# Diff-attention's last norms and its output projection merged into one block by chunks of tokens, and the gate matmuls moved to the end of a step in the RWKV heads' norm

**Profiler page.** One profiled execution on the slowest core, in us unless ns is written; L12 is line 12 of the kernel. 1 busy time (PEld: TensorE's weight loads), 2 busy tenths in 40 slices (PEclk: granted clock), 3 DMA queues, 4 the chain that ended last, 5 costly groups with the idle time before them and its releaser, 6 DMA issues. The chain is left out here.

```text
span 3709.5 us, 65784 instructions
## 1 busy us (share of the span) xinstructions
PE 3383.9 (91%) x28998; PEld 2811.6 (76%) x28998; DVE 1197.2 (32%) x2052; ACT 868.5 (23%) x1570; POOL 459.7 (12%) x375
## 2 busy tenths in 40 slices
PE   5999687889999999979999699998779899999997
PEld 3667344569999999945555499998345699999997
DVE  1099653241111111343344333432212411112114
ACT  2001234232121111201345233231211321111112
POOL 0000110002222222100010111111000112222121
PEclk8999798899999999989999799998678899999998
DMA  2113352111111111022233422321300111111111
GB/s 79 52 49 86 124 161 101 34 34 50 48 42 50 39 51 50 28 65 60 70 130 107 102 47 46 61 47 36 122 0 0 40 40 53 38 54 46 38 52 67
DMA packets 174969, 222.33 MB, mean 60 GB/s; under 512 B 104771, under 2 KB 126020, under 8 KB 173796
## 3 DMA queue, kind: packets, MB, share of 16 engines
q1 hardware_dynamic: 162260, 174.42, 16.5%
q0 software_dynamic: 12432, 43.80, 3.3%
HBM read 180.63 MB, written 37.55 MB: 59 GB/s over the span
## 5 line engine op out<-in xcount | busy, mean ns | idle before, releaser
L2512 PE MATMUL f_out<-f_u_hi,f_weights_hi 128*128 128x352 f32 x2112 | 686.8, 325 | 26.0 <-POOL f_weights_lo L2487 24.8
L2513 PE MATMUL f_out<-f_u_lo,f_weights_hi 128*128 128x352 f32 x2112 | 679.8, 322 | 0.0
L2514 PE MATMUL f_out<-f_u_hi,f_weights_lo 128*128 128x352 f32 x2112 | 679.1, 322 | 0.0
L2487 POOL TENSOR_TENSOR f_weights_lo<-f_weights,f_weights_hi 128x1024 fp32r<-128x1024 f32 (+2 forms) x168 | 323.1, 1924 | 1740.3 <-ACT f_weights_hi L2534 1740.3
L1357 PE MATMUL rf_out<-rf_mixed,rf_weights 128*128 128x352 f32 (+2 forms) x1344 | 413.8, 467 | 23.7 <-DVE rf_mixed L1516 23.7
L2512 PEld LDWEIGHTS f_out<-f_u_hi,f_weights_hi 128*128 128x128 f32 x2112 | 398.2, 189 | 31.8 <-POOL f_weights_lo L2487 26.5
L2513 PEld LDWEIGHTS f_out<-f_u_lo,f_weights_hi 128*128 128x128 f32 x2112 | 399.2, 189 | 0.0
L2514 PEld LDWEIGHTS f_out<-f_u_hi,f_weights_lo 128*128 128x128 f32 x2112 | 398.1, 189 | 0.0
L1357 PEld LDWEIGHTS rf_out<-rf_mixed,rf_weights 128*128 128x128 f32 (+2 forms) x1344 | 246.9, 186 | 185.5 <-issue 49.4
L2595 DVE TENSOR_TENSOR f_product<-f_out,f_gate 128x352 f32<-128x352 f32 x132 | 69.1, 524 | 860.5 <-PE f_out L2514 857.8
L2512 PE MATMUL f_out<-f_inner_hi,f_weights_hi 128*128 128x352 f32 x1056 | 341.4, 323 | 4.0 <-DVE f_inner_lo L2606 4.0
(11 more groups left out here) (355 smaller groups left out, 4436.2 us busy)
## 6 DMA issues: line engine op xcount, KB each, us to landing
f_weights<-in_w_gu SPq DMA_DIRECT2D x88, 512.0 KB, 3.5
f_weights<-in_w_down SPq DMA_DIRECT2D x48, 256.0 KB, 2.6
rf_weights<-in_w_rkv SPq DMA_DIRECT2D x24, 512.0 KB, 3.6
f_weights<-in_w_down SPq DMA_DIRECT2D x32, 320.0 KB, 2.9
all_hT<-in_x SPq DMA_DIRECT2D x2, 4224.0 KB, 13.3
all_hT<-in_cache_k SPq DMA_DIRECT2D x32, 256.0 KB, 4.8
all_hT<-in_cache_k POOLq DMA_DIRECT2D x32, 256.0 KB, 4.2
all_hT<-in_cache_v SPq DMA_DIRECT2D x32, 256.0 KB, 4.0
```

The costliest lines, as they stand in the source:

```text
L2487: pool.tensor_tensor(lo[:, s, :w], raw[:, s, :w], hi[:, s, :w].bitcast(F32), ALU.subtract).then_inc(lo_ready, 1)
L2512: pe.matmul(out, hi[:, s, w], x_hi, start=(k == 0), stop=False)
L2513: pe.matmul(out, hi[:, s, w], x_lo, start=False, stop=False)
L2514: last = pe.matmul(out, lo[:, s, w], x_hi, start=False, stop=(k == parts - 1))
```

**Timings so far.**

| what | value |
|---|---|
| median of 3 runs | 3701.88 us (3701.42 to 3707.04) |
| the profiled execution | 3711.42 us |
| its span | 3709.5 us |
| PE busy (matmul records) | 3383.9 us, 91% of the span |
| DVE, ACT, POOL busy | 1197.2, 868.5, 459.7 us |
| mean granted TensorE clock | 0.942 of full |
| stages `fin` and `wo` | 618.8 to 799.6 us of the span |
| stage `hw` | 2616.2 to 2910.3 us |

**Computes.**

```
# layer 0: differential attention (4 heads of 128) beside a convolution module (512 channels)
o = attend(i, q, k, v, lam)
o = rmsnorm(o, p['subln'][i], SUBLN_EPS) * (1.0 - lam_init)          # per head of 128
...
y = layernorm(y + b.astype(y.dtype), ln_g, ln_b)                    # over the 512 channels
return jax.nn.silu(y), xp[:, -(CONV_WIDTH - 1):]
...
mix = jnp.concatenate([o.reshape(Bn, T, A_WIDTH), c], axis=-1) @ p['w_out_ab'][i]
...
h = h + mix
f = rmsnorm(h, p['norm_ffn'][l])
# layer 1: RWKV-7, 16 heads of 64
yn = ((ys - mean) * lax.rsqrt(var + GN_EPS)).reshape(B, T, D)        # per head
yn = yn * p['rwkv_lnx_g'][i].astype(F32) + p['rwkv_lnx_b'][i].astype(F32)
out = ((yn + bonus).astype(u.dtype) * g) @ p['rwkv_wo'][i]
```

**Change tried.**

1. `finish_mix` and `add_projection` become one block, stage `fw`. It works by chunks: norms of chunk 0, then for each chunk 8 projection tiles, between which the norms of the next chunk are placed. The weights (8 x 512 KB) are loaded whole at the block's start, ahead of the residual on the same queue (SP). The projection has two banks in place of six; the rest hold the sums. The order of the residual's squares is `BY_CHUNK`.
2. In `finish_heads` PE's call `gates(s - GATE)` moves from behind `mean_sum(s)` to the end of the step.

```
-                    if 0 <= s - GATE < UNITS_:
-                        gates(s - GATE)
                     if s >= LAG:
                         project(s - LAG)
                     if 0 <= s - 1 < UNITS_:
                         var_sum(s - 1)
+                    if 0 <= s - GATE < UNITS_:
+                        gates(s - GATE)
```

The core of the new block (the removed functions stand above):

```
+                for m in range(KD):
+                    sp.dma_start(w_out[:, m], A["w_out"][m]).then_inc(weights_in, 16)
                 sp.dma_start(hT[:], A["x"]).then_inc(reloaded, 16)
...
+                def project(w):
+                    n, m = divmod(w, KD)
+                    if w == 0:
+                        pe.wait_ge(weights_in, 16 * KD)
+                    if m == 0:
+                        pe.wait_ge(head_normed, AH * (n + 1))
+                        pe.wait_ge(gated, BT * (n + 1))
+                    if w >= 2:
+                        pe.wait_ge(added, w - 1)
...
+                means(0)
+                head_sums(0)
+                variances(0)
+                for w in range(NCH * KD):
+                    n, m = divmod(w, KD)
+                    project(w)
+                    if n + 1 < NCH:
+                        if m == 0:
+                            means(n + 1)
+                        if m == 1:
+                            head_sums(n + 1)
+                        if m == 2:
+                            variances(n + 1)
...
+                head_squares(0)
+                conv_squares(0)
+                logs(0)
+                roots(0)
+                gates(0)
+                for w in range(NCH * KD):
+                    n, m = divmod(w, KD)
+                    if n + 1 < NCH:
+                        if m == 0:
+                            head_squares(n + 1)
+                        if m == 1:
+                            conv_squares(n + 1)
+                        if m == 3:
+                            logs(n + 1)
+                            roots(n + 1)
+                        if m == 5:
+                            gates(n + 1)
+                    act.wait_ge(added, w + 1)
+                    norm.square(act, w)
...
+                shift(0)
+                centre(0)
+                normalize(0)
+                dve.wait_ge(reloaded, 16)
+                for w in range(NCH * KD):
+                    n, m = divmod(w, KD)
+                    if n + 1 < NCH:
+                        if m == 0:
+                            shift(n + 1)
+                        if m == 1:
+                            centre(n + 1)
+                        if m == 4:
+                            normalize(n + 1)
+                    dve.wait_ge(projected, w + 1)
+                    x = hT[:, m, chunk(n)]
+                    dve.tensor_tensor(x, out[w % 2][:, :TC], x, ALU.add).then_inc(added, 1)
+                    if w:
+                        norm.add(dve, w - 1)
```

More of the change, by code:

```diff
@@ L1111, in _, with means @@
-                pe.wait_ge(shifted, 2 * BT)
-                pe.wait_ge(taken, (AH - 1) * NCH)
-                for n in range(NCH):
-                    for c in range(BT):
[L1115 to L1124, removed]
+                def means(n):
+                    pe.wait_ge(shifted, BT * (n + 1))
+                    if n:
+                        pe.wait_ge(centred, BT * n)
+                    for c in range(BT):
+                        mm = pe.matmul(mean[:, :TC], K.ones, mixT[:, AH + c, chunk(n)], start=(c == 0), stop=(c == BT - 1))
+                    mm.then_inc(mean_done, 1)
@@ new lines, in project @@
+                def project(w):
[7 more added lines that the diff above has]
+                        pe.wait_ge(added, w - 1)
+                    for k in range(KD):
+                        mm = pe.matmul(out[w % 2][:, :TC], w_out[:, m, k * P:(k + 1) * P], mixT[:, k, chunk(n)],
+                                       start=(k == 0), stop=(k == KD - 1))
+                    mm.then_inc(projected, 1)
@@ L1126, in _ @@
+                norm.total_sum(pe, NCH - 1, heads[NCH - 1])
             @block.scalar
             def _(act):
[L1128 to L1135, removed]
-                    for n in range(NCH):
-                        act.activation(stat[:, h % 2, chunk(n)], banks[h % 2][n][:, :TC], ACT.Ln, scale=1.0 / P,
-                                       bias=K.ln_eps).then_inc(taken, 1)
-                    act.wait_ge(taken, (h + 1) * NCH)
-                    act.activation(stat[:, h % 2], stat[:, h % 2], ACT.Exp, scale=-0.5).then_inc(rooted, 1)
@@ new lines, in roots, with gates @@
+                def roots(n):
+                    for x in (AH, *range(AH)):
+                        act.wait_ge(logged, ALL * (n + 1))
+                        act.activation(stat[:, x], stat[:, x], ACT.Exp, scale=-0.5).then_inc(rooted, 1)
+                def gates(n):
+                    for c in range(BT):
+                        act.wait_ge(conv_normed, BT * n + c + 1)
+                        act.activation(mixT[:, AH + c, chunk(n)], mixT[:, AH + c, chunk(n)], ACT.Silu,
+                                       bias=cbt[:, c:c + 1], scale=cg[:, c:c + 1]).then_inc(gated, 1)
@@ L1164, in _ @@
-                for h in range(AH):
-                    if h == 0:
-                        dve.wait_ge(gain_ready, 1)
-                    dve.wait_ge(rooted, h + 1)
-                    dve.scalar_tensor_tensor(mixT[:, h], mixT[:, h], gain[:, 0:1], stat[:, h % 2],
-                                             ALU.mult, ALU.mult).then_inc(read, 1)
-                dve.wait_ge(summed, AH + 1)
-                for n in range(NCH):
-                    last = dve.tensor_scalar(mean[:, chunk(n)], banks[0][n][:, :TC], 1.0 / (BT * P), None, ALU.mult)
@@ L1183, in attention_layer @@
+                norm.add(dve, NCH * KD - 1)
 def attention_layer(nc, hT, rstd, K, cst, vec, A, O):
```

168 lines of the change are left out of this document (84 added, 84 removed).

**Forecast.** PE was taken as the bound, busy 91% of the span, so time lies only where it idles or runs at low clock. Savings of 24 and 59 us, together 83, off 3701.9 gave 3618.7 us; range 3600 to 3648.

**Effect.** Faster: a run takes 2.3% less time than it did.

The changed kernel takes 3617.48 us (median of 4 runs, 3616.68 to 3621.95) against 3701.97 for the kernel before (4 runs on the same chip, 3701.42 to 3707.04): ratio 0.9771, 95% interval 0.9754 to 0.9788, so 84.5 us less. The forecast was 3618.7. The profiled execution took 3616.70 us, its span is 3614.8, its mean granted clock 0.957 (before 0.942).

What follows compares the result with a forecast made beforehand.

Steps and rivals of the forecast that it cites:

- Part 1: `fin` and `wo` as one block `fw`: 156.8 us in place of 180.8, saving 24 us.
- The prologue: Start of `fw`, a chain through all engines for chunk 0 before the first projection tile: 18.6 us.
- rival D: Prologue of `fw`: a drain at each of three table switches, at twice 1.3 us, giving 3623 us; chance 2%.
- The wait for the residual: `fw`: the residual lands after 24 us, delaying chunk 1's shifts and means; 1 us, up to 4 in the range.
- Part 2: `hw` with gates at the step's end: saves 59 us, as 10.6 + 3 + 45.8.
- The early steps: `hw` steps without projection: 6.75 us in place of 8.08, eight of them 10.6 us, plus 3 us for one or two at full clock.
- The ten steps: `hw` steps with projection: 87.0 us against 132.8, two at 7.4 and eight at 8.6 us, plus 3.4 for start-up.
- The wait that takes the place: `hw` projecting steps: the projection waits for DVE's add behind the centring, 8 times, some 1.2 us each.
- Rival A: `hw`: the add's wait lowers the clock in each of 8 projecting steps, 27 us, giving 3646 us; chance 8%.
- Rival B: `hw`: the clock stays up without a projection too, eight steps take 4.5 not 6.75 us, giving 3604 us; chance 12%.
- Rival C: `fw`: the projection with two banks waits for adds and runs at low clock, 127 us more, giving 3746 us; chance 2%.
- E: `hw`: the moved gates gain nothing as DVE's chain starts later, only the `fw` block's gain is left, 3678 us; chance 3%.

Runs made afterwards that it cites:

- add_first: The changed kernel with DVE's add placed ahead of the centring in each step of `hw`; 3601.75 us, ratio 0.9740 to the kernel before.
- fill: The changed kernel with two unused matmuls added in each of 13 early `hw` steps without a projection; 3608.66 us, ratio 0.9735 to the kernel before.
- part2: The kernel before with only the gates moved to the step's end, its two stages `fin` and `wo` kept; 3643.94 us, ratio 0.9852.
- x_first: The changed kernel with the residual's load ahead of the weights' loads on the same queue in `fw`; 3622.45 us, ratio 0.9781 to the kernel before.
- serial: The changed kernel with `fw`'s norms of the next chunk after a chunk's last projection tile, without overlap; 3637.83 us, ratio 0.9812 to the kernel before.
- dve_only: The changed kernel with DVE's `hw` order add, norm, centring and the gates back behind the mean; 3575.71 us, ratio 0.9652 to the kernel before.
- before_dve: The kernel before with one edit, DVE's `hw` order add, norm, centring of the next unit; 3604.13 us, ratio 0.9735.

**Why the prediction was right, step by step.**

**Part 1, forecast 156.8 us, measured 156.0.** The prologue was given 18.6 us and took 19.1: up to the last square 8.2 (forecast 8.5), table and `Ln` 3.6 (3.7), table and `Exp` 3.3 (3.4), table and `Silu` 3.7 (3.0), the one part that was too small. The three table loads are 1.28 us with no gap that could be a drain, so rival D is refuted, and with it, for this kernel, what the Trainium skill ("ScalarE: Activation LUTs", section "What ACT_TABLE_LOAD costs") says of a drain per switch: here the measurement decides. The low clock at the start cost 1.7 us on the first tile (6.65 from its start to the add, against 4.9), not 3. The wait for the residual was given 1 us and cost PE none: it landed 23.1 us after the stage's start (forecast 24), and the shifts behind it ended 1.0 us before PE asked. The margin is thin: a few us more of transfer would be PE's. Then 23 tiles and 24 sums from add to add, 638.9 to 762.6: 123.7 us, where 108.9 + 14.2 = 123.1 stood. Two banks cost nothing: PE waits for `added` nowhere in `fw`. The tail took 6.6 (6.4). So the small excess of prologue, sums and tail was outweighed by 2.3 us that were set aside for the clock and the residual and not needed.

**Part 2, forecast 59 us, measured 57.7.** The early steps, from the stage's start to the mean of the first step with a projection, went from 76.5 to 63.4 us: 13.1, forecast 13.6. The loop is 6.91 and not 6.75 us, with 1.25 idle and not 1.1; one step ran at full clock (4.85) and one changed (5.99), so the "one or two" was right. The ten steps from there on went from 136.6 to 91.9. Here two slips cancel. Ten steps were priced at 87.0 and took 91.9: 8.87 and not 8.6 a step (2.2 us in eight), 3.4 for the two falls, less 0.7 for the start, which was dear in the forecast. And the 132.8 us that they were held against began at the first gate, not at the mean ahead of it, 3.7 us too late. The saving was 44.7, forecast 45.8; that it came so close is luck, and by the table of slow tiles it could have been 3.4 us more or less.

**The wait that takes the place** of the one removed was named with its place and size: L2322 for the add of L2405, eight times, 1.14 us against 1.2. `add_first` shows that it was one: taken away, 1.38 us a step return.

**Rival A** was half right and was given too little. The clock fell in two of eight projecting steps, not in all, and cost 3.4 us, not 27: a fall costs 1.7 us and not the 3.4 that the rival put on it. The forecast's own term for it was nothing, and it had named a fall in a projecting step as a sign of being wrong; that sign came. Over the five traces with this wait it is 1.6 falls, 2.7 us, in the mean. The forecast let attention's 84% at a clock of 1.00, with 86% reckoned for these steps, stand as a reason against any fall; the trace of the changed kernel shows falls with PE busy 82.9 of 91.9 us. The Trainium skill ("TensorE: Matmul & The Clock Gate", section "A second HAM failure mode: psum-queue depth-cycling") says that frequent micro-idles can make the clock oscillate: here it did, twice in 90 us, and not once in the projecting steps of the four kernels where the idles were gone.

**Rival B** did not come about in the change (clock 0.57 in those steps), but `fill` shows that its state exists and what it costs to get there: 4.86 us a step, forecast 4.5. The one interval that the change has at full clock is 4.85.

**Rival C** needed waits of 2.4 us for the add; there were none. **E** fell with `part2`.

What the prediction did not see is what was left. It read the chain mean, centring, norm, gate from the earlier trace rows as something to cover with matmuls, and never asked why DVE's norm of an older unit stood behind the centring of a new one. Nothing in the data asks for it: norm of unit s-5 needs no mean of unit s. That one question was worth 98 us, where the change has 84.5.

**What to carry to other kernels.**

When an engine waits in every step for another one, write down the loop that closes through both lists, and ask of each operation in it whether data put it there or only its place in a list; first move work that waits for fresh data behind work that doesn't (here two lines of DVE's list), and only then cover what is left with other work. An engine that idles a little in each step can pay twice through its clock, so count a step at both clocks, and expect also short idles to bring single falls, now more and now fewer, so that a gain of a few us is not read from one trace. In a merged block the gain is in what stands between the tiles (22 of 25 us here), and a load that is wanted first goes first in its queue.

**What the runs showed of the hardware that was not expected.**

- TensorE's clock fell behind some idles of 1.14 us in each 8.87 us and not behind others like them: in `hw`'s projecting steps 0, 1, 1, 2 and 4 times of eight in the traces of `part2`, `x_first`, `serial`, the change and `fill`, 1.7 us lost each. It stood at 1.00 through 35 us of `fill` with 0.65 us idle in each 4.86. In `dve_only` it fell after an idle of 1.04 us in a stretch of short matmuls, in `before_dve` after none of the same three. In `hw` before, it fell after idles of 2.4 us and more.
- Adding 26 matmuls whose results nobody uses kept the clock at 1.00 in place of 0.57 and made `hw` 6.3 us shorter (9.7 before the steps with a projection); the whole kernel is at 0.9735 against 0.9771, with intervals that just overlap.
- Loads on one queue landed in the order of their issue: with the residual first the last weights were there 23.5 us after the stage's start, with the weights first they were there before 19.1 us, and the residual 23.1 us after.
- A stage that nothing touched (attention) differed by up to 7 us between the profiled executions, 216.8 to 224.1 us: as much as a small change is worth, so that single stages are compared, and the total by medians.
